# The middle tap of the up projection's convolution, moved from VectorE to ScalarE

### What does this kernel compute?

```python
def depthwise_conv(x, w, b):              # w: (3, channels), zero padding at both ends
    y = lax.conv_general_dilated(x, w[:, None, :], window_strides=(1,), padding='SAME', ...,
                                 feature_group_count=C)
    return y + b

def conv_ffn(h, lp):
    up = depthwise_conv(h @ lp['ffn_up'], lp['ffn_dw'], lp['ffn_dw_b'])
    gate, val = up[..., :D_FF], up[..., D_FF:]
    return (jax.nn.silu(gate) * val) @ lp['ffn_down']
```

### What was edited?

ScalarE, after copying a tile into `up_x`, now computes weight times value plus bias of the middle tap itself and writes it to `up_y`. VectorE no longer does so: it waits for the two ScalarE results of a pair and adds the two outer taps. One of its drains goes with it. Two semaphores are new: `up_mid` counts the middle taps, `up_padded` tells ScalarE once per layer that the padding columns are cleared. A wait on `act_ready` guards the reuse of `up_y`.

```diff
+        up_mid = sem("up_mid")
+        up_padded = sem("up_padded")
...
                         ac.wait_ge(up_copied, L * (2 * FFC) + (j + 1) + i * 4)
                         ac.sem_inc(set_empty[j], 1)
+
+                        def col(name, tap=0):
+                            at = PCOL[name] + tap * 2 * FFC + j
+                            return par[:, i * 4 + at:i * 4 + at + 1] if isinstance(i, int) else par[:, bass.ds(i * 4 + at, 1)]
+                        if first and j == 0:
+                            ac.wait_ge(up_padded, L + 1)
+                        if not first and j % 2 == 0:
+
+                            ac.wait_ge(act_ready, L * FFC + (q - 1) + i * 2)
+                        ac.activation(up_y[:, j, :], up_x[:, j, 2:2 + CONV_TOK], ACT.Identity, scale=col("ffn_dw", 1), bias=col("ffn_dw_b"))\
+                            .then_inc(up_mid, 1)
...
                 dv.drain()
+                dv.sem_inc(up_padded, 1)
...
-                        dv.wait_ge(up_copied, L * (2 * FFC) + (2 * q + 2) + i * 4)
-                        for v in range(2):
-                            j = 2 * q + v
-                            dv.tensor_scalar(up_y[:, j, :], up_x[:, j, 2:2 + CONV_TOK], col("ffn_dw", v, 1), col("ffn_dw_b", v), ALU.mult, ALU.add)
+                        dv.wait_ge(up_mid, L * (2 * FFC) + (2 * q + 2) + i * 4)
                         for tap in (0, 2):
-                            dv.drain()
                             for v in range(2):
                                 j = 2 * q + v
                                 last = dv.scalar_tensor_tensor(out=up_y[:, j, :], in0=up_x[:, j, 1 + tap:1 + tap + CONV_TOK], scalar=col("ffn_dw", v, tap),
                                                                in1=up_y[:, j, :], op0=ALU.mult, op1=ALU.add)
+                            if tap == 0:
+                                dv.drain()
```

### What did one profiled run look like?

One profiled execution on the slowest core, in us unless ns is written; L12 is line 12 of the kernel. 1 busy time (PEld: TensorE's weight loads), 2 busy tenths in 40 slices (PEclk: granted clock), 3 DMA queues, 4 the chain that ended last, 5 costly groups with the idle time before them and its releaser, 6 DMA issues.

```text
span 2539.5 us, 43718 instructions
## 1 busy us (share of the span) xinstructions
PE 2326.1 (92%) x14742; PEld 2194.1 (86%) x14742; DVE 1818.6 (72%) x2328; ACT 549.2 (22%) x1093; POOL 1433.6 (56%) x1326
## 2 busy tenths in 40 slices
PE   6798899999988999989969989999999799998996
PEld 5796569999978999989959756899999699998985
DVE  7768775445589998976684886654457899989566
ACT  1213351111031111123221244311112211112232
POOL 1458655555545666655535778355556366665551
PEclk9999999999989999999979999999999799999997
DMA  5120103333321323312203101233333123322221
GB/s 225 53 65 14 38 18 119 121 120 97 126 79 54 121 91 120 99 59 71 69 28 93 31 17 38 90 101 122 114 101 129 38 92 121 97 92 87 75 64 52
DMA packets 100399, 212.04 MB, mean 83 GB/s; under 512 B 10176, under 2 KB 17728, under 8 KB 100288
## 3 DMA queue, kind: packets, MB, share of 16 engines
q1 hardware_dynamic: 83584, 148.97, 19.5%
q10 hardware_dynamic: 16704, 61.64, 6.8%
HBM read 207.66 MB, written 2.92 MB: 83 GB/s over the span
## 4 chain that ended last, share of the span: by engine, by line
PE 46%; DVE 24%; DVEq 19%; issue 5%; ACT 3%; DMA 2%; ACTq 0%; POOL 0%; SPq 0%; POOLq 0%
PE ps L568 27%; PE ps L981 9%; DVEq L1957 5%; DVEq L1508 4%; DVEq L1963 4%; DVE ada_part L1505 4%; DVE up_t L1967 3%; PE ps L760 2%; DVE up_y L1955 2%; PE ps L587 2%; DVE sq_sum L1433 2%; PE ps L844 1%; DVE x L1529 1%; DVE yb L1527 1%; ACT up_t L1367 1%
## 5 line engine op out<-in xcount | busy, mean ns | idle before, releaser
L497 POOL TENSOR_SCALAR w_hi<-w_raw 128x512 fp32r<-128x512 f32 x552 | 402.0, 728 | 919.6 <-PE ps L568 310.9
L501 POOL TENSOR_TENSOR w_lo<-w_raw,w_hi 128x512 fp32r<-128x512 f32 (+2 forms) x576 | 776.0, 1349 | 83.1 <-issue 4.7
L568 PE MATMUL ps<-h_hi,w_hi 128*128 128x320 f32 x2688 | 620.2, 312 | 2.6 <-POOL w_lo L501 2.6
L568 PE MATMUL ps<-h_lo,w_hi 128*128 128x320 f32 x2688 | 615.8, 310 | 0.0
L568 PE MATMUL ps<-h_hi,w_lo 128*128 128x320 f32 x2688 | 615.5, 310 | 0.0
L568 PEld LDWEIGHTS ps<-h_hi,w_hi 128*128 128x128 f32 x2688 | 451.3, 189 | 4.9 <-issue 2.5
L568 PEld LDWEIGHTS ps<-h_hi,w_lo 128*128 128x128 f32 x2688 | 452.5, 189 | 0.0
L568 PEld LDWEIGHTS ps<-h_lo,w_hi 128*128 128x128 f32 x2688 | 452.5, 189 | 0.0
L1505 DVE SCALAR_TENSOR_TENSOR ada_part<-ada_raw,cond,ada_part 128x384 f32<-128x384 f32 x448 | 358.8, 841 | 17.1
L1960 DVE SCALAR_TENSOR_TENSOR up_y<-up_x,par,up_y 128x644 f32<-128x644 f32 x176 | 201.3, 1184 | 13.9 <-issue 12.7
L1980 DVE TENSOR_TENSOR a_lo<-act,a_hi 128x640 fp32r<-128x640 f32 x80 | 128.8, 1613 | 102.4 <-ACT a_hi L1381 99.4
(11 more groups left out here) (288 smaller groups left out, 3794.9 us busy)
## 6 DMA issues: line engine op xcount, KB each, us to landing
w_raw<-in_w_lin_dram SPq DMA_DIRECT2D x360, 256.0 KB, 2.6
ada_raw<-in_w_ada_dram ACTq DMA_DIRECT2D x32, 1536.0 KB, 6.8
w_raw<-in_w_merge_dram SPq DMA_DIRECT2D x144, 256.0 KB, 2.7
ada_pre<-in_w_ada_dram ACTq DMA_DIRECT2D x4, 2048.0 KB, 17.4
w_raw<-in_w_merge_dram SPq DMA_DIRECT2D x48, 128.0 KB, 2.0
pw<-in_w_pair_dram SPq DMA_DIRECT2D x8, 640.0 KB, 3.9
x<-in_x_dram ACTq DMA_DIRECT2D x8, 320.0 KB, 15.9
out_y_dram<-x SPq DMA_DIRECT2D x8, 320.0 KB, 2.2
```

Of the source, the lines that this page charges most:

```text
L497: pool.tensor_scalar(w_hi[:, s, 0:n * P], raw, 1.0, 0.0, ALU.mult, ALU.add)
L501: last = pool.tensor_tensor(w_lo[:, s, part], w_raw[:, s, part], w_hi[:, s, part], ALU.subtract)
L568: last = pe.matmul(ps[:, 2 * s + j, 0:HALF], w, a[:, j * HALF:(j + 1) * HALF], start=(k == 0 and i == 0), stop=(k == total - 1 and i == 2))
```

### How long did it take before?

| | |
|---|---|
| median of 3 runs | 2543.48 us (2542.4 to 2546.11) |
| the profiled execution, its span | 2541.41 us, 2539.5 us |
| busy over the span: TensorE, VectorE, ScalarE, GpSimd | 92%, 72%, 22%, 56% |
| first layer, 830 to 1000 us: TensorE, VectorE busy of 170 us | 166.45, 152.86 us |
| 1080 to 1100 us: TensorE busy of 20 us, granted clock | 20.00 us, 1.00 |
| 1100 to 1120 us: TensorE busy of 20 us, granted clock | 12.51 us, 0.83 |
| 1120 to 1140 us: TensorE busy of 20 us, granted clock | 20.00 us, 1.00 |
| second layer, 2330 to 2350 us: TensorE busy of 20 us, granted clock | 12.52 us, 0.83 |
| waits of TensorE in the second layer, 2050 to 2370 us | 7.5 us for `a_lo` (L1980), 5.8 us for `ada_part` (L1505) |

### What was expected?

The prediction took VectorE to pace the up phase, holding TensorE; mostly removing waits of 5.5 and 7.5 us, plus some 2 us of clock, gave 12 to 13 us a layer, 25 in two: 2518 us, range 2509 to 2533.

### Did it help?

Faster: a run takes 0.81% less time than it did.

The changed kernel takes 2522.83 us (median of 4 runs, 2520.67 to 2525.15) against 2542.94 us for the kernel before, measured beside it. The ratio is 0.9919, 95% interval 0.9906 to 0.9931: 20 us less. The profiled execution has a span of 2518.9 us.

A forecast was written before the change was run, and what follows sets the result against it.

The forecast's parts named there:

- Which engine paced: Up phase: VectorE paces without slack; TensorE, busy 166.45 of 170 us, waits only for VectorE, 5.5 and 7.5 us.
- TensorE sets the pace afterwards: Up phase, three pairs of tiles: VectorE would need about 42.5 us, TensorE about 44.5, so TensorE paces.
- the wait for ScalarE: Each up-phase pair, behind the tanh: ScalarE about 3.5 us, VectorE about 3, so perhaps 0.5 us returns as a wait.
- the hand-over to the down projection: Up to down projection: most of TensorE's 7.5 us wait goes, and some 2 us more from its 0.83 clock.
- the waits inside the up phase: TensorE's waits for VectorE's modulation sums in the up phase: the 5.5 us mostly go.
- 25 us: Whole kernel: predicted gain in two layers, at 12 to 13 us a layer.
- The way to the other side: Up phase: ScalarE's middle taps with waits cost over 2 us more per pair; about 2587 us; chance of slower 0.06.

### Why was the prediction right, and where its sum was off?

**The main cause.** VectorE held TensorE back in the up projection. Taking the middle tap off VectorE freed TensorE from that, and this alone is worth 35 us: with the tap left out on every engine the kernel took 2510.06 us against 2545.67 us. ScalarE doing the tap takes 14 of them back, which leaves the measured 20 us (2522.83 against 2542.94 us, ratio 0.9919).

**Which engine paced was read rightly.** TensorE was busy for 166.45 of 170 us and looked like the limit, but its few waits all named VectorE, and VectorE never waited there for a copied tile. Two runs show that VectorE's total was the cause: without the middle tap (2510.06 us), and with all taps kept but half of the modulation sums left out (2515.22 us), TensorE's waits for the sums vanish, and the time falls by 1.4% and 1.2%. Where VectorE's work is cut does not matter much. VectorE's waits for ScalarE count like its work: the changed kernel and the one without any middle tap have VectorE busy for 1760.6 and 1758.1 us, and yet lie some 14 us apart.

**TensorE sets the pace afterwards: right.** For three pairs of tiles with one modulation group VectorE was put at 46.1 us before the change and 42.5 us after it, TensorE at 44.5 us. 46.1 us was the longest of six such rounds in the first layer; their mean was 45.25 us. TensorE's pace is 43.6 us, the same in the changed kernel (43.56), without any middle tap (43.58) and with half the sums (43.57). The 44.5 us are what its 166.45 us of busy time give (1121 matmuls then, 300 in three pairs), and two stretches of that ran at the lower clock. Six rounds of 43.57 instead of 45.25 us make 10.1 us, by which the phase ends earlier. VectorE did not get ahead, as 42.5 us would have let it. In the changed kernel its outer taps of the first pair begin 23.1 us after TensorE's last product of that pair; from the fourth pair on the distances are 17.7, 13.1 and 8.3 us in turn, and they stay so until the last step. Without any middle tap they fall to 10.6, 4.9 and 1.8 us. VectorE and ScalarE wait only for each other in these rounds, so why they settle at exactly TensorE's pace is not shown.

**Mis-sized: the wait for ScalarE.** ScalarE's taps stand between its copies and VectorE's taps, and the prediction put the wait that comes of it at 0.5 us a pair. The trace after has 14 such waits in the first layer, 1.2 us each, 17.3 us. It was built from copies of 1.0 us and a tap of 0.75 us; the tap takes 0.93 us, with 0.25 to 0.33 us between copies and tap, so ScalarE needs 3.95 us behind a tanh, not 3.5, and VectorE is done after 2.84. With ScalarE's taps kept and VectorE's put back, the kernel takes 20 us more than before the change (2565.83 against 2545.67 us): the taps are on the path.

**Mis-sized: the hand-over to the down projection.** Most of its 7.5 us, and the slow clock behind it, were to go, as the last convolution would no longer lag. It did still lag: the wait fell by 2.4 us to 5.1 us. With the middle tap left out on every engine, the gap in front of the down projection closes, only 0.9 us of wait is left inside it, and the granted clock stays at 1.00. In the changed kernel the slow clock did not go either: the first 10 us of the down projection ran at 0.50 and 0.89 of full clock, which by the estimate (1 - clock) x 5 us costs 3.1 us. Before the change they ran at 0.59 and 1.00, which cost 2.1 us by the same estimate.

**Mis-sized the other way: the waits inside the up phase.** They were counted as 5.5 us, of which 5.2 went. But the phase ended 10.1 us earlier, for the waits cost more than their own length. Behind two of the seven the clock fell, which cost 3.1 us more. And around the twelve small matmuls of a group TensorE spent 1.52 us on top of a wait, but only 1.26 us where there was none: 1.6 us in the layer. The remaining 0.2 us had been gained before the phase began.

**The sum.** In the first layer 10.1 us in the up phase and 2.4 us at the hand-over, less 1.7 us lost again in the down phase, make 10.8 us. Of the 1.7 us, 1.0 us is the slow clock at its start; the rest fell in its later part, where the granted clock drops to 0.78 and 0.67 in the changed kernel and stays at 1.00 in the kernel before. Other runs have such late drops too (0.68 with half the modulation sums left out), so they are not laid to the change. The second layer gains 9.0 us; there the clock had fallen behind only one of the seven groups before the change. Together they make the 20 us. That 25 us came so near is in part luck, two errors of opposite sign: less came from the hand-over, and more from the waits inside the phase, whose cost in clock was not foreseen.

**The way to the other side did not occur.** That way, to 2587 us, asked for ScalarE's taps and waits to cost 2 us more per pair than the taps they replace. They cost 1.2 us in about two of three pairs, against 1.1 to 2.4 us that VectorE's taps took.

### What carries over to other kernels?

An engine at 98% busy can still be the one that is held: look at whom its few waits name, and whether the engine named ever waits for it in turn. When work moves to an idle engine, its place in that engine's order decides what it gives back: here the tap stands behind the tanh and the copies, so an engine that is 25% busy still cost VectorE 1.2 us in two pairs of three. (This is read from the trace; no run put the tap at another place.) An engine that has only just been sped up to the other's pace keeps most of its lag to the end, so waits at a hand-over need more relief than waits in the middle.

### What was not expected of the hardware?

- Behind waits of only 0.86 and 1.07 us, each followed by twelve one-column matmuls, the granted clock was down for the next 3.7 us in two places of the first layer's up phase. Behind others of 1.07 and 1.16 us it was not, nor in the second layer behind one of 0.86 us. The 5.5 us of waits cost some 10 us in all.
- The outer taps on VectorE, unchanged, had a median of 971 ns before and 1232 ns after. They stayed at 1230 to 1235 ns with no middle tap anywhere and returned to 988 ns when VectorE's middle tap was put back, so what goes with the slow ones is the missing VectorE instruction, not ScalarE's new one. Together they grew from 201.3 to 220.7 us, a quarter of the 78.9 us that the removed instructions had taken. One part of the gated product went the other way (69.3 to 43.9 us) and one with the taps (50.0 to 70.6 us), so the instructions traded time among themselves.
- The trace says which outer taps are slow. In the changed kernel 66 of the 176 outer taps share no time with GpSimd's subtraction for the low part of the weights (`w_lo`, L503), and every one of them took 874 to 893 ns; the 110 that do share time with it took 889 to 1926 ns, 1678 ns at the median. Before the change it was 87 taps of 874 to 893 ns and 89 of 970 to 1927 ns, so the taps became slower as more of them fell beside that instruction. The middle tap of before shows the same (47 of 601 to 611 ns without, 41 of 832 to 1591 ns with it). GpSimd's splitting itself waits for TensorE (80 waits, 96.0 us, in that phase of the changed kernel), so by these collisions TensorE's beat can reach VectorE; whether that is what holds VectorE's rounds at 43.56 us is not shown, and no run moved GpSimd's work. The Trainium skill, page "SBUF — State Buffer", section "SBUF: two separate sides", says that VectorE, for an instruction with two inputs in SBUF, and GpSimd, for one that reads SBUF, take one and the same pair of ports, which whoever starts first holds for the whole instruction. This trace agrees: 28 of the 66 fast taps ran beside GpSimd's other instruction (`w_hi`, L499), had begun before it in every case, and took 874 to 889 ns.
